# Differential scores by two stacked matmuls, with a new order of the heads' tail work

### Which function is being tuned?

```python
def differential_attention(q1, q2, k1, k2, v, lam, scale):
    def block(lo, hi):
        mask = chunk_causal_mask(lo, hi)          # chunks of 64 frames
        s1 = einsum('bqhd,bkhd->bhqk', q1[:, lo:hi], k1[:, :hi]) * scale
        s2 = einsum('bqhd,bkhd->bhqk', q2[:, lo:hi], k2[:, :hi]) * scale
        p = masked_softmax(s1, mask) - lam * masked_softmax(s2, mask)
        return einsum('bhqk,bkhd->bqhd', p, v[:, :hi])
    ...                                           # lo in 0, 128, 256, 384
out_a = rms_norm(differential_attention(...), a_out_norm) * (1.0 - lam_0)
```

### What was edited?

Each score block is now made of two matmuls. One has the high part of q in rows 0 to 63 and the low part of q in rows 64 to 127, against the high part of k in both halves of the rows; the other has the high part of q against the low part of k, with zeros in rows 64 to 95 and the mask's chunk indicators in rows 96 to 103. High q and high k are each needed at two places, which two ScalarE copies of 64x1024 per head make (`a_dup_act`). The mask matmul is gone, and k is copied and subtracted in two halves. Scores of the last query block go to the banks TRQ and TRK, so the transposes of the next q and k wait for the exponentials. The head's sums and its spread factor use the bank OUT. ScalarE and VectorE treat the transposed probabilities ahead of the next q and k, all score blocks come before the head sums, and the spread comes after the first half of `ob_pe`. The low part of the normalised output of heads 0 to 2 is made by GpSimd.

```diff
 
     M0 = B_QK
-    (akhi, aklo), end = pair("ak", [P, SEQ], at=bq0)
-    (aqhi, aqlo), end = pair("aq", [P, 2, SEQ], at=end)
-    assert end <= bq0 + 4 * (4 * SEQ + 4 * NB * A_DIM + 4 * NB * B_ROPE)
+    aq1, end = place("aq1", [P, 2, SEQ], F32R, at=bq0 + 4 * 4 * SEQ)
+    ak1, end = place("ak1", [P, 2, SEQ], F32R, at=end)
+    assert end <= cursor[0]
...
     def a_score_of(b, j):
         if b < 2:
             return bank[b][:, 256 * j:256 * j + 256]
-        return bank[(2, 6)[j]][:, 0:384] if b == 2 else bank[j][:]
+        return bank[(2, 6)[j]][:, 0:384] if b == 2 else bank[(TRQ, TRK)[j]][:]
 
     def a_scores_pe(pe, u, b):
         if b == 0:
             pe.wait_ge(*at_a("qlo", 2 * u + 2))
-            pe.wait_ge(*at_a("klo", u + 1))
+            pe.wait_ge(*at_a("klo", 2 * u + 2))
+            pe.wait_ge(S("a_dup"), 2 * u + 2)
             if u == 0:
-                pe.wait_ge(S("a_zero"), 4)
+                pe.wait_ge(S("a_rows"), 4)
                 pe.wait_ge(S("h_plo"), 3 * B_HEADS)
             else:
                 pe.wait_ge(*at_a("plo", 3 * u))
...
             pe.wait_ge(S("va_lo"), NB + 2)
         w = SW[b]
         for j in range(2):
-            if b == 3:
-                pe.wait_ge(*at_a("e", 8 * u + 2 * j + 2))
             o = a_score_of(b, j)
-            for n, (a, c) in enumerate(((aqhi, akhi), (aqhi, aklo), (aqlo, akhi))):
-                nc.tensor.matmul(o, a[:, j, b * P:(b + 1) * P], c[:, 0:w], start=(n == 0), stop=False,
-                                 skip_group_check=True)
-            last = nc.tensor.matmul(o[:, w - 256:w], ident_r[:], cmask[:, 0 if b == 0 else 1, :], start=False,
-                                    stop=True, skip_group_check=True)
+            for n, (a, c) in enumerate(((aq1, ak1), (aq2, ak2))):
+                last = nc.tensor.matmul(o, a[:, j, b * P:(b + 1) * P], c[:, j, 0:w], start=(n == 0), stop=(n == 1),
+                                        skip_group_check=True)
             if j or b == 3:
                 last.then_inc(S("h_s"), 1)
...
-                pe.wait_ge(S("a_og"), u)
+                pe.wait_ge(S("a_on"), u)
...
-            pe.wait_ge(*at_a("qlo", 2 * u))
-            pe.wait_ge(*at_a("klo", u))
-            wait(pe, "a_on", u - 1)
+            pe.wait_ge(*at_a("e", 8 * u - 1))
         for i in range(NB):
             last = nc.tensor.transpose(bank[TRQ][:, i * P:(i + 1) * P], qa[:, u // 2, i, P * (u % 2):P * (u % 2) + P], M["ident"])
         last.then_inc(S("h_qt"), 1)
         pe.wait_ge(S("pj_k"), u // 2 + 1)
+        if u:
+            pe.wait_ge(*at_a("e", 8 * u))
         for i in range(NB):
             last = nc.tensor.transpose(bank[TRK][:, i * P:(i + 1) * P], ka[:, u // 2, i, P * (u % 2):P * (u % 2) + P], M["ident"])
         last.then_inc(S("h_kt"), 1)
...
         act.wait_ge(*at_a("qt", u + 1))
         for j in range(2):
             r = slice(64 * j, 64 * j + 64)
-            nc.scalar.activation(aqhi[r, j, :], bank[TRQ][r, :], ACT.Copy).then_inc(S("h_qhi"), 1)
+            nc.scalar.activation(aq1[0:A_DIM, j, :], bank[TRQ][r, :], ACT.Copy).then_inc(S("h_qhi"), 1)
         act.wait_ge(*at_a("kt", u + 1))
-        nc.scalar.activation(akhi[:], bank[TRK][:], ACT.Copy).then_inc(S("h_khi"), 1)
+        for j in range(2):
+            r = slice(64 * j, 64 * j + 64)
+            nc.scalar.activation(ak1[0:A_DIM, j, :], bank[TRK][r, :], ACT.Copy).then_inc(S("h_khi"), 1)
+
+    def a_dup_act(act, u):
+        act.wait_ge(*at_a("qhi", 2 * u + 2))
+        nc.scalar.activation(aq2[0:A_DIM, :, :], aq1[0:A_DIM, :, :], ACT.Copy).then_inc(S("a_dup"), 1)
+        act.wait_ge(*at_a("khi", 2 * u + 2))
+        nc.scalar.activation(ak1[A_DIM:P, :, :], ak1[0:A_DIM, :, :], ACT.Copy).then_inc(S("a_dup"), 1)
 
     def a_qk_dve(dve, u):
         for j in range(2):
             dve.wait_ge(*at_a("qhi", 2 * u + j + 1))
             r = slice(64 * j, 64 * j + 64)
-            nc.vector.tensor_tensor(aqlo[r, j, :], bank[TRQ][r, :], aqhi[r, j, :], ALU.subtract).then_inc(S("h_qlo"), 1)
-        dve.wait_ge(*at_a("khi", u + 1))
-        nc.vector.tensor_tensor(aklo[:], bank[TRK][:], akhi[:], ALU.subtract).then_inc(S("h_klo"), 1)
-
-    def a_zero_pool(pool):
+            nc.vector.tensor_tensor(aq1[A_DIM:P, j, :], bank[TRQ][r, :], aq1[0:A_DIM, j, :],
+                                    ALU.subtract).then_inc(S("h_qlo"), 1)
+        for j in range(2):
+            dve.wait_ge(*at_a("khi", 2 * u + j + 1))
+            r = slice(64 * j, 64 * j + 64)
+            nc.vector.tensor_tensor(ak2[0:A_DIM, j, :], bank[TRK][r, :], ak1[0:A_DIM, j, :],
+                                    ALU.subtract).then_inc(S("h_klo"), 1)
+
+    def a_rows_pool(pool):
 
         pool.wait_ge(S("h_s"), 3 * B_HEADS)
         pool.wait_ge(S("pj_add"), 4)
         pool.wait_ge(S("w_lo"), 14 + B_HEADS - 1)
-        for n, t in enumerate((aqhi, aqlo)):
-            nc.gpsimd.memset(t[64:128, 0, :].bitcast(F32), 0.0).then_inc(S("a_zero"), 1)
-            pool.wait_ge(S("a_zero"), 2 * n + 1)
-            nc.gpsimd.memset(t[0:64, 1, :].bitcast(F32), 0.0).then_inc(S("a_zero"), 1)
-            pool.wait_ge(S("a_zero"), 2 * n + 2)
+        for n, t in enumerate((aq2, ak2)):
+            nc.gpsimd.memset(t[A_DIM:M0, :, :].bitcast(F32), 0.0).then_inc(S("a_rows"), 1)
+            pool.wait_ge(S("a_rows"), 2 * n + 1)
+            nc.gpsimd.tensor_copy(t[M0:P, 1, :], t[M0:P, 0, :]).then_inc(S("a_rows"), 1)
+            pool.wait_ge(S("a_rows"), 2 * n + 2)
...
     def a_osum_pe(pe, u):
         pe.wait_ge(S("a_osq"), u + 1)
-        if u < A_HEADS - 1:
-            pe.wait_ge(*at_a("klo", u + 2))
-        rs_sum_pe([(osq, P)], M["ones"][:, 0:1], 1, TRK)
+        pe.wait_ge(S("a_og"), u + 1)
+        rs_sum_pe([(osq, P)], M["ones"][:, 0:1], 1, OUT if u < A_HEADS - 1 else TRK)
 
     def a_omean_dve(dve, u):
         dve.wait_ge(S("rs_sum"), SUM[f"o{u}"] + 1)
         dve.wait_ge(S("a_l0"), u + 1)
         dve.wait_ge(S("rs_root"), ROOT[f"o{u}"])
-        nc.vector.scalar_tensor_tensor(col(T_M, NB), bank[TRK][:, 0:NB], 1.0 / (2 * A_DIM), col(T_L0, NB), ALU.mult,
+        nc.vector.scalar_tensor_tensor(col(T_M, NB), bank[OUT if u < A_HEADS - 1 else TRK][:, 0:NB], 1.0 / (2 * A_DIM), col(T_L0, NB), ALU.mult,
                                        ALU.add).then_inc(S("rs_mean"), 1)
 
     def a_ospread_pe(pe, u):
-        if u < A_HEADS - 1:
-            pe.wait_ge(*at_a("qlo", 2 * u + 4))
-        rs_spread_pe(pe, f"o{u}", TRQ)
+        rs_spread_pe(pe, f"o{u}", OUT if u < A_HEADS - 1 else TRQ)
 
     def a_on_dve(dve, u):
         dve.wait_ge(S("rs_spread"), SPREAD[f"o{u}"] + 1)
         dve.wait_ge(S("a_og"), u + 1)
-        nc.vector.tensor_tensor(on[:], on[:], bank[TRQ][:], ALU.mult).then_inc(S("a_on"), 1)
+        nc.vector.tensor_tensor(on[:], on[:], bank[OUT if u < A_HEADS - 1 else TRQ][:], ALU.mult).then_inc(S("a_on"), 1)
 
     def a_mhi_act(act, u):
         act.wait_ge(S("a_on"), u + 1)
         nc.scalar.activation(mhi[:, u, :], on[:], ACT.Copy).then_inc(S("h_mhi"), 1)
+
+    def a_mlo_pool(pool, u):
+        pool.wait_ge(*at_a("mhi", u + 1))
+        nc.gpsimd.tensor_tensor(mlo[:, u, :], on[:], mhi[:, u, :], ALU.subtract).then_inc(S("h_mlo"), 1)
 
...
             for u in range(A_HEADS):
+                if u:
+                    a_mlo_pool(pool, u - 1)
                 lo(22 + u)
...
+                if u == B_HEADS - 1:
+                    a_dup_act(act, 0)
                 if u in (5, 7):
                     va_act(act, 2 + u // 2, 0)
                     va_act(act, 2 + u // 2, 1)
...
                 if u:
                     a_osq_act(act, u - 1)
                 a_exp_act(act, u, 0)
-                if u:
-                    rs_act(act, f"o{u - 1}", NB)
                 if u == 0:
                     b_mhi_act(act, B_HEADS - 1)
                 a_exp_act(act, u, 1)
                 a_exp_act(act, u, 2)
+                if u:
+                    rs_act(act, f"o{u - 1}", NB)
                 a_exp_act(act, u, 3)
                 if u:
                     a_mhi_act(act, u - 1)
                 a_l0_act(act, u)
+                for c in range(3):
+                    a_pt_act(act, u, c)
                 if u < A_HEADS - 1:
                     a_qk_act(act, u + 1)
-                for c in range(3):
-                    a_pt_act(act, u, c)
+                    a_dup_act(act, u + 1)
                 hi_static(act, 22 + u)
...
+                a_max_dve(dve, u, 2)
+                a_max_dve(dve, u, 3)
                 if u:
                     a_omean_dve(dve, u - 1)
-                a_max_dve(dve, u, 2)
+                a_probs_dve(dve, u, 0)
                 if u:
                     rs_newton_dve(dve, f"o{u - 1}", NB, Z_O)
-                a_max_dve(dve, u, 3)
-                a_probs_dve(dve, u, 0)
                 a_probs_dve(dve, u, 1)
                 if u:
                     a_on_dve(dve, u - 1)
                 a_probs_dve(dve, u, 2)
-                if u:
```

(42 more changed lines are left out.)

### What does the profiler show before the change?

The page is one execution under the profiler, slowest core; times in us unless marked ns, Lnnn a source line. Parts: engine busy times, 40 slices in busy tenths (PEclk is TensorE's granted clock), DMA queues, the critical chain, the costliest instruction groups (busy, mean ns, idle before and its releaser), DMA issues.

```text
span 1267.0 us, 16841 instructions
## 1 busy us (share of the span) xinstructions
PE 1243.5 (98%) x6244; PEld 1053.1 (83%) x6244; DVE 566.4 (45%) x975; ACT 592.4 (47%) x979; POOL 550.4 (43%) x283
## 2 busy tenths in 40 slices
PE   9999989999999999999989999999999999999999
PEld 8899878788888888888878888887888888888887
DVE  8756687642221022221288888886322210122210
ACT  5779776543322122233377788884433221222320
POOL 4577821364454344456332222223644453344542
PEclk9999999999999999999999999999999999999999
DMA  6221111223232223332221112111323332232331
GB/s 212 86 67 51 50 34 34 63 84 117 99 123 94 68 98 99 106 114 80 67 68 50 58 58 66 50 50 34 116 100 99 102 108 89 84 99 94 114 116 41
DMA packets 29349, 105.95 MB, mean 84 GB/s; under 512 B 3376, under 2 KB 3888, under 8 KB 29296
## 3 DMA queue, kind: packets, MB, share of 16 engines
q1 hardware_dynamic: 29152, 105.20, 25.3%
q10 hardware_dynamic: 144, 0.02, 0.0%
HBM read 103.11 MB, written 2.10 MB: 83 GB/s over the span
## 4 chain that ended last, share of the span: by engine, by line
PE 85%; DVE 8%; ACT 3%; issue 2%; POOL 1%; DMA 0%; SPq 0%; POOLq 0%; ACTq 0%
PE bank L348 23%; PE bank L349 23%; PE bank L352 23%; PE bank L1534 3%; PE bank L1565 2%; PE bank L1481 1%; PE bank L1386 1%; PE bank L374 1%; PE bank L1388 1%; PE bank L1387 1%; DVE cs_lo L1509 1%; PE bank L1058 1%; ACT pn L1106 1%; PE bank L969 1%; PE bank L971 1%
## 5 line engine op out<-in xcount | busy, mean ns | idle before, releaser
L337 POOL TENSOR_TENSOR w_lo<-wraw,w_hi 128x1024 fp32r<-128x1024 f32 (+4 forms) x180 | 456.7, 2538 | 653.7 <-ACT w_hi L325 653.6
L348 PE MATMUL bank<-h_hi,w_hi 128*128 128x512 f32 x896 | 350.9, 392 | 0.1
L349 PE MATMUL bank<-h_lo,w_hi 128*128 128x512 f32 x896 | 349.0, 389 | 0.0
L325 ACT ACTIVATE w_hi<-wraw 128x1024 fp32r<-128x1024 f32 (+4 forms) x180 | 198.2, 1102 | 243.5 <-DVE x L673 125.6
L352 PE MATMUL bank<-h_hi,w_lo 128*128 128x512 f32 x896 | 221.8, 389 | 0.0
L348 PEld LDWEIGHTS bank<-h_hi,w_hi 128*128 128x128 f32 x896 | 168.2, 188 | 36.2 <-issue 1.1
L352 PEld LDWEIGHTS bank<-h_hi,w_lo 128*128 128x128 f32 x896 | 168.2, 188 | 34.9
L349 PEld LDWEIGHTS bank<-h_lo,w_hi 128*128 128x128 f32 x896 | 168.3, 188 | 34.3
L348 PE MATMUL bank<-f_hi,w_hi 128*128 128x512 f32 x352 | 136.9, 389 | 0.0
L349 PE MATMUL bank<-f_lo,w_hi 128*128 128x512 f32 x352 | 136.9, 389 | 0.0
L636 ACT ACTIVATE f_hi<-fa 128x512 f32 (+1 forms) x44 | 27.8, 632 | 217.2 <-DVE fa L662 217.2
(11 more groups left out here) (285 smaller groups left out, 1985.4 us busy)
## 6 DMA issues: line engine op xcount, KB each, us to landing
wraw<-in_w_in SPq DMA_DIRECT2D x120, 512.0 KB, 3.3
wraw<-in_w_down SPq DMA_DIRECT2D x32, 704.0 KB, 4.1
wraw<-in_w_ab SPq DMA_DIRECT2D x20, 512.0 KB, 3.4
x<-in_xt SPq DMA_DIRECT2D x8, 256.0 KB, 6.7
out<-x SPq DMA_DIRECT2D x8, 256.0 KB, 2.0
wraw<-in_w_ab SPq DMA_DIRECT2D x4, 416.0 KB, 6.8
wraw<-in_w_ab SPq DMA_DIRECT2D x2, 384.0 KB, 3.2
wraw<-in_w_ab SPq DMA_DIRECT2D x2, 256.0 KB, 2.8
```

The source lines that it names most:

```text
L325: nc.scalar.activation(whi[:, s, at:at + width], wraw[:, s, at:at + width], ACT.Copy).then_inc(S("w_hi"), 1)
L337: nc.gpsimd.tensor_tensor(wlo[:, s, at:at + width], wraw[:, s, at:at + width], whi[:, s, at:at + width], ALU.subtract).then_inc(S("w_lo"), 1)
L348: nc.tensor.matmul(out_bank, w, src_hi[kt], start=(kt == 0), stop=False)
L349: nc.tensor.matmul(out_bank, w, src_lo[kt], start=False, stop=False)
```

### How fast was the old version?

| | before |
|---|---|
| median (lowest to highest) of 3 runs | 1268.74 us (1267.94 to 1269.54) |
| the profiled execution: its time, its span | 1269.42 us, 1267.0 us |
| granted TensorE clock, mean | 0.999 of full speed |
| busy PE, PE weight load, DVE, ACT, POOL | 1243.5, 1053.1, 566.4, 592.4, 550.4 us |
| 180 to 200 us: busy PE, DVE, ACT, POOL | 19.41, 15.16, 13.27, 2.40 us |
| 200 to 220 us: busy PE, DVE, ACT, POOL | 19.42, 15.17, 13.56, 2.40 us |
| head sum matmuls (`a_osum_pe`) within head 1's score pass | 0.95 us |
| one maximum of 128x512, two of 128x384, two of 128x512 (DVE) | 0.69, 1.02, 1.28 us |
| one exponential of 128x256, 128x512 (ACT) | 0.56, 0.78 us |
| weight-load idle in 155 to 250 us that ended with DVE's probabilities, with ACT's exponentials | 3.1, 2.6 us |

### Did it help?

New time over old: 1.0063, so slower.

The changed kernel took 1276.29 us (median of 4 runs, 1275.26 to 1278.02), the kernel before beside it 1268.54 us: a ratio of 1.0063, interval 1.0051 to 1.0075. It is 7.75 us slower, outside the predicted range. The profiled execution has a span of 1274.6 us (before 1267.0) at a mean granted clock of 0.995 (before 0.999). TensorE is busy for less time than before, 1238.9 us against 1243.5, and the kernel is slower all the same.

The account below looks back on a forecast made before the run. The prediction took the kernel as bound by TensorE, 98% busy. It summed +3.4 us (head 1's late start), +0.2 (two middle heads) and -0.6 (the end) to +3.0 us: 1271.7 us, range 1266.0 to 1274.5.

Parts of the forecast that it names:

- A head's score pass loses 2.2 us of TensorE's time: Differential heads' score pass on TensorE: streamed columns fall from 10,496 to 5,632, saving 2.2 us a head, 8.8 in all.
- Softmax chain, first score to transposes, 10.8 us instead of 11.4: VectorE and ScalarE work from a head's first score to its probability transposes: about 10.8 us, so only 0.6 of 2.2 survives.
- Transposes to the next scores, 6.7 us, set by the duplicates: Between heads: next scores wait for probabilities 2.1, q and k 2.4, duplicates 2.1 us; 6.7 us where it was 5.8.
- Head 0 loses 2.4 us at its scores, and head 1 starts 3.4 us late: Before head 0 nothing hides the duplicates: first scores lose 2.4 us; with 0.9 us behind the transposes, head 1 starts 3.4 late.
- The last head saves 0.6 us and nothing follows: Last differential head: having no successor, it keeps the 0.6 us its shorter score pass leaves.
- The way to not slower: VectorE packs tighter without the score-bank wait, probabilities come 2 us earlier a head, near 1264 us; faster 0.20, same 0.37.
- the expected gain: TensorE time removed from the score passes of the four differential heads: 2.2 us a head, 8.8 us in all.

### Why was the prediction wrong?

The forecast was 3.0 us slower, 1271.7 us with a range to 1274.5; measured was 7.75 us slower, 1276.29 us. The direction was right, the size was not. From the last latent head's probability transposes to the head sums of head 3 the traces show 8.45 us more, 5.45 more than the 3.0 forecast: 2.9 of them in the softmax chains of heads 1 to 3 and 2.5 behind the last head's transposes. In the rest the forecast was within 0.2 us.

**The main cause of the measured outcome** is a collision that the forecast does not contain. In heads 1 to 3 GpSimd's subtraction of a weight chunk (2.4 us) now falls on VectorE's scaled negation of the first maxima, an operation on 128x2 elements. It takes 1.84 us instead of 0.16, and the whole softmax chain hangs on it. With that subtraction moved later on GpSimd alone, the kernel took 1271.41 us instead of 1276.29: 4.9 us of the 7.75. From scores to probability transposes a head took 9.88 us instead of 11.56. In the traces that edit saved 6.8 us of the stretch above, 5.0 of them in the three collisions and 1.7 by a clock that fell less, the second cause below.

The subtraction had moved. Before the change it began 3.1 us after head 0's probability transposes (174.12 to 177.20) and was over before the next scores. After it, the subtraction of the same chunk began 7.6 us after them (176.03 to 183.60), next to the maximum. About half of that comes from ScalarE's two duplicates, 2.1 us, which stand ahead of the high weights: with those of heads 1 to 3 left out it began 5.4 us after the transposes (175.70 to 181.10) and held the operation for 0.26 us only. The other 2.3 us come from the rest of the change; that they lie in the new order of ScalarE's list and the split copy of k is read from that list and not shown by a run.

The Trainium skill, page "SBUF — State Buffer", section "Who interferes with whom", says that a VectorE instruction with two SBUF inputs contends with a GpSimd instruction that reads SBUF, and it calls the shared ports "an exclusive lock". The trace agrees: the small operation ended at 186.00 and GpSimd's at 185.98, while the maximum of PSUM data beside it kept its 0.69 us. The trace of the kernel before had shown it once, in head 0: the same operation took 0.91 us and ended at 167.37, GpSimd's multiplication of k at 167.35.

**The second cause** is TensorE's clock. The forecast let TensorE wait and put the clock at nothing. But in head 3, after waits of 2.01 us ahead of the spread matmuls and 1.90 us ahead of the transposes, the granted clock stood at 0.50 (1.2 GHz) just when TensorE's own work set the pace. Probability transposes to head sums took 10.64 us instead of 8.12, and head 2 lost another 0.5 us. With discarded matmuls in these waits, transposes to head sums took 7.89 us and the kernel 1274.1 us, 2.2 us less, for more work; the intervals of the two ratios overlap, so this saving is shown in the stretch and only likely in the whole time. The first wait is not needed for the lower clock: with it filled or short, 0.23 to 0.62 us, and the 1.90 us left, the same part took 9.29 to 9.51 us. With both causes taken away, the subtraction later and the second wait of head 3 filled, the kernel took 1269.07 us, 0.9 us more than the kernel before beside it (1268.14). The Trainium skill, page "TensorE: Matmul & The Clock Gate", section "What's actually happening", says that "the default state is throttled, and activity releases the throttle"; the windows show that order, TensorE busy 2.25 and 1.84 us of 4 and then the lower clock.

Point by point:

- *A head's score pass loses 2.2 us of TensorE's time.* Right: it takes 2.64 us (182.69 to 185.33) where it took 4.8. Heads 1 to 3 were longer all the same.
- *Softmax chain, first score to transposes, 10.8 us instead of 11.4.* This step failed. Measured 11.56, with the collision (12.09 in head 2, where the clock fell as well); without it 9.88. So the chain was over-estimated by 0.9 us, and the 1.68 us of the collision was missing. Without the collision the maxima ended 4.8 us after the first score (forecast 5.1), and the exponentials ran from 1.9 to 7.3 us (forecast 2.3 to 7.8). The two errors partly hide each other: 0.76 us a head too little in the forecast, 2.3 us in three heads; the clock in head 2 adds 0.5.
- *Transposes to the next scores, 6.7 us, set by the duplicates.* Right: 6.66, 6.66 and 6.76, each with a wait of 0.7 us for the second duplicate. Without the later duplicates it is 5.93.
- *Head 0 loses 2.4 us at its scores, and head 1 starts 3.4 us late.* Right once counted from the last latent head's transposes: 2.6 and 3.5 us (156.66 to 182.69 is 26.03, before 157.42 to 179.93 is 22.51). In the profiled execution of the changed kernel the stage began 0.76 us earlier.
- *The last head saves 0.6 us and nothing follows.* Failed: it lost 0.2 us to its transposes and 2.5 us behind them, at the lower clock.
- *The way to not slower: the probabilities come 2 us earlier in each head.* Not seen in the changed kernel. The tighter packing that it supposes is there once GpSimd is out of the way, 1.5 us a head (11.38 to 9.88), and it just pays for the duplicates.

So where did the expected gain go? TensorE's 2.2 us in each of heads 1 to 3 are gone from the score pass, but the probability transposes behind it wait for the softmax on VectorE and ScalarE. What the change lets loose there, 1.5 us in each of three heads (11.38 to 9.88), is used up by the duplicates: 0.7 us in each of those heads and 2.6 us before head 0. The collision and the clock are then the net loss.

That the duplicates of head 0 cost 2.6 us is read from the traces alone; no run took them away. Also open is what sets when the clock falls. Around head 0, from 156 to 174 us, it was low at different times in all six traces of the changed kernel and its variants and never in the kernel before, yet from the last latent head's transposes to head 0's all six took 19.36 to 19.39 us. Nor does the length of a wait tell: in the changed kernel head 1 had the same 2.04 us ahead of the spread as head 2 and kept 1.00.

### What carries over to other kernels?

When a copy is added to an engine's list, follow what stands behind it: here 2.1 us of copies, with a new order of the list, moved another engine's 2.4 us operation onto the one small instruction that a chain hangs on, and that cost 1.7 us a head where the copies themselves cost 0.7. The 160 ns operation that showed 1.84 us was waiting, though the trace counts all of it as busy. So compare the end of an overlong operation with the ends of those beside it, in the kernel before too: one instance of 0.91 us stood there.

Where matmuls are taken out and the stretch is paced by other engines, count TensorE's new waits and look at the granted clock behind them before counting a gain. Work that fills a wait can be free or better than free.

### What did the runs show of the hardware?

VectorE's operation on 128x2 elements, both inputs in SBUF, was held to the end of GpSimd's 128x1024 subtraction: 1.84 us against 0.16, three times out of three, and 0.42 us where only the end of the subtraction overlapped it. Beside GpSimd's 128x1024 multiplication in the kernel before it took 0.91 us and ended with it. Maxima of PSUM data beside the same subtraction kept 0.69 us.

After waits of 2.01 and 1.90 us with 1.16 us of matmuls between them TensorE ran at 1.2 GHz, with the starts of 128x512 matmuls 0.43 us apart instead of 0.23. With the subtraction later the first of these waits was 0.36 us and the second 1.89, and the granted clock was still 0.50 from 227 to 230 us. With 17 discarded matmuls in these waits the clock stayed at 1.00, and the kernel was 2.2 us faster with more work on its busiest engine.
